# Storing keys and values once, and turning a chunk's third and fourth key page together

## The chip, the cores and the metric

The kernel runs on one core of one Trainium2 chip. The metric is the device time of one execution in microseconds (us); lower is better.

## The reference

The reference is one inference step of a hybrid decoder layer. One input projection `z = rms_norm(x) @ w_in` feeds three token mixers: forgetting attention (branch A, 8 heads of 64), gated linear attention (branch B) and a short gated convolution (branch C). They are merged and projected back. A prompt of 2048 rows and a sample group of 8 sequences of 8 rows share the weights, and each sample sequence also attends to 8192 cached rows in pages of 128. Besides `y`, the keys and the values of branch A are outputs themselves. Cut to what matters here:

```
qa, ka, va, ... = split_columns(z)                    # ka, va: 512 columns each
k_all = concat(k_past, ka); v_all = concat(v_past, va)  # k_past = cache_k[page_table]
ya = fox_attention(qa, k_all, v_all, cum_f[offset:], cum_f, q_pos, k_pos)   # softmax(q.k*scale + decay) @ v
return out, ka, va, logf, ...
```

## The kernel before

The program is four stages in a row: `project` (0 to about 1870 us), `attend_prompt`, `attend_sample` (about 2253 to 3099 us) and `merge_and_project`. Float32 products are made from rounded high parts and remainders, so most operands exist as a `hi` and a `lo` tile.

**`project`** makes z in column blocks of 512 by row tiles of 128; there are 17 row tiles, the last with the 64 sample rows. A finished tile of 128x512 (256 KB) lies in the ring `z_sb` and is stored by `store`: to the scratch tensor z (L741), and for the blocks Z_KA and Z_VA a second time, to the outputs `k_prompt`/`k_sample` and `v_prompt`/`v_sample` (L748). SP issues all these DMAs in a fixed order. The first block made is Z_VA (0 to about 190 us). There each row tile is also normalised and turned for the later blocks, and SP does for each tile, in this order: two operands to the scratch tensor `hops` (L691), the finished z tile twice (L741, L748), the small tail columns (`store_tail`, L759, which waits for DVE's L1204), the load of a further x tile (`load_x`, L657), and further operands (L688, L691). ACT begins a tile with the squares of x (L932), which need the x load; PE turns the tile (L1402) after DVE's L1131. Z_KA is made from about 1040 us on.

**`attend_prompt`** loads Q, K and V of each head from z, the first two heads by `load_next` (L854) in `project`, the others at L1771. It also loads the sample rows of Q, K and V into the tile `tok`, three DMAs of 128 rows (L1789), of which the last 64 rows are padding that `store_pads` has written into z.

**`attend_sample`** handles the 8 sequences in 16 chunks of 4 pages each, 128 chunks in all. Two chunks are a segment. Each engine runs one loop over g = 0 to 131, and in round g it works on several chunks at once. PE: `turn(g, j)` transposes page j of the keys into one of two PSUM buffers (L2667, four transposes), `first_passes(g-1)` makes the scores (L2673, L2674), `third_pass(g-1)` adds the decay (L2693), `weigh(g-4, half)` multiplies the weights by the values (L2730, L2731, and for a new sequence L2725, L2726), and on odd g `turn_weights` transposes the exponentials (L2710). ACT copies each turned page out of PSUM as the high part (`high`, L2403), and makes the exponentials of a segment on odd g (`exp`, L2428). DVE makes the remainder (`low_keys`, L2514), which frees the PSUM buffer, and also the running maximum (L2532 to L2548), the high part of the values (`high_values`, L2520), the remainders of the weights (L2553, L2558), the accumulation (`keep`, L2566 and L2569, on even g) and a division at the end of a sequence (L2595). POOL makes the remainder of the values (L2381), and SP loads key and value pages (L2292). The two buffers are what ties the engines:

```
def turn(g, j):
    if j == 0:
        pe.wait_ge(k_loaded[g % RING], 16 * CP * (g // RING + 1))
    wait_from(pe, klo_ready, g * CP + (j - 1))
```

`klo_ready` counts the finished `low_keys`, so turn j needs the remainder of the page two turns earlier (turn 2 that of page 0, turn 3 that of page 1, and turn 1 of the next chunk that of page 3).

Of the kernel before, what the change touches and what calls it, by code (L numbers as in the profile page):

```python
# [156 lines left out]

def wait_from(eng, sem, count):

    if not isinstance(count, int) or count > 0:  # L160
        eng.wait_ge(sem, count)


def project(nc, arena, x_all, g_norm, w_main, w_tail, h_ops, z, tail_t, kv_out, g_gla, conv_w, state_conv, ext_prompt, ext_sample,
# [55 lines left out]
    def stores(u):  # L220
        b, t = OUTS[u]
        return 2 if b in (Z_KA, Z_VA) or (b == Z_CC and t == PROMPT_TILES - 1) else 1
# [81 lines left out]
    with ExitStack() as stack:  # L304
# [343 lines left out]
        def _(sp):  # L648
# [79 lines left out]
            def store(u):  # L728
# [5 lines left out]
                if b == Z_CC and t == LAST:  # L734
# [7 lines left out]
                if b in (Z_KA, Z_VA):  # L742
                    prompt, sample = kv_out[b]
                    if t < LAST:
                        dst = prompt.rearrange("l n t h d -> (l n t) (h d)")[rows, :]
                    else:
                        dst = sample.rearrange("l n t h d -> (l n t) (h d)")
                    sp.dma_start(dst, src).then_inc(done, 16)  # L748
# [94 lines left out]
            def load_next(i):  # L843
# [9 lines left out]
                src = z[b, 0:SEQ, h * HEAD_DIM:(h + 1) * HEAD_DIM].rearrange("(t p) c -> p t c", p=P)  # L853
# [738 lines left out]
def attend_prompt(nc, arena, z, y_a, cache_logf, cache_k, page_table, decay_past):  # L1592
# [28 lines left out]
    with ExitStack() as stack:  # L1621
# [135 lines left out]
        def _(sp):  # L1757
# [6 lines left out]
            def load(h):  # L1764
# [4 lines left out]
                for b, dst, done in ((Z_KA, k_of(h), k_loaded), (Z_QA, q_of(h), q_loaded), (Z_VA, v_of(h), v_loaded)):  # L1769
                    src = z[b, 0:SEQ, h * HEAD_DIM:(h + 1) * HEAD_DIM].rearrange("(t p) c -> p t c", p=P)  # L1770
# [7 lines left out]
            def begin_sample():  # L1778
# [9 lines left out]
                for i, b in enumerate((Z_QA, Z_KA, Z_VA)):  # L1788
                    sp.dma_start(arena.tok[:, i], z[b, SEQ:ROWS, :]).then_inc(arena.tok_loaded, 16)  # L1789
# [367 lines left out]
def attend_sample(nc, arena, z, cache_k, cache_v, logf, decay_past, y_a, o_gla, branch_a):  # L2157
# [24 lines left out]
    with ExitStack() as stack:  # L2182
# [210 lines left out]
        def _(act):  # L2393
# [72 lines left out]
            for g in range(G + 7):  # L2466
# [27 lines left out]
                if is_chunk(g):  # L2494
                    high(g, 2)
                if odd and is_seg(s):
                    exp(s)
                if is_chunk(g):
                    high(g, 3)
# [10 lines left out]
        def _(dve):  # L2510
# [96 lines left out]
            for g in range(G + 7):  # L2607
# [31 lines left out]
                if g == 1:  # L2639
                    dve.wait_ge(tok_loaded, 48)  # L2640
# [3 lines left out]
                if is_chunk(g):  # L2644
                    low_keys(g, 2)
                if not odd and is_seg((g - 6) // 2):
                    keep((g - 6) // 2)
                if is_chunk(g):
                    low_keys(g, 3)
# [11 lines left out]
        def _(pe):  # L2661
# [73 lines left out]
            pe.wait_ge(tok_loaded, 48)  # L2735
# [6 lines left out]
            for g in range(G + 4):  # L2742
# [15 lines left out]
                if is_chunk(g):  # L2758
                    turn(g, 2)
                if is_chunk(g - 4):  # L2760
                    weigh(g - 4, 0)
                if is_chunk(g):
                    turn(g, 3)
# [409 lines left out]
def build(nc, a, o):  # L3173
# [14 lines left out]
    with ExitStack() as stack:  # L3188
        arena = Arena(nc, stack)
        project(nc, arena, a["x_all"], a["g_norm"], a["w_main"], a["w_tail"], h_ops, z, tail_t,  # L3190
# [55 lines left out]
```

## Time and profile before

| what | value |
| --- | --- |
| runs | 3643.61, 3643.92, 3645.72 us |
| median | 3643.92 us |
| profiled execution, its own time | 3641.52 us |
| its span | 3639.8 us |
| PE busy | 3415.4 us (94%) |
| DVE busy | 2193.9 us (60%) |
| ACT busy | 1797.8 us (49%) |
| POOL busy | 1653.6 us (45%) |
| DMA | 818.82 MB, mean 225 GB/s |

The profiled execution took 1.7 us more than its span, and 2.4 us less than the median. PE is TensorE's matmuls, DVE is VectorE, ACT is ScalarE, POOL is GpSimd, SP is SyncE; a `q` behind an engine's name is its queue, on which it issues DMAs. The busy times are averages over the stages, so a stage is read from its own stretch.

### The profile page before, as it was taken

To read this page: it belongs to the slowest core of one execution; us is meant where nothing else is said; L and a number is where in the kernel's file an instruction comes from. 1 tells how busy PE (TensorE), PEld (TensorE's weight loads), DVE (VectorE), ACT (ScalarE), POOL (GpSimd) and SP (SyncE) were. 2 spreads that over 40 slices of the span, in tenths; PEclk is the share of its full clock that TensorE was granted. 3 is DMA by queue.
4 is the path that set the end of the run, shared out by engine and by line. 5 is a ranking of instruction groups with operands and counts; after the bars stand their busy time and mean duration, and the time that the engine had idled before them with its cause. 6 is when DMAs were issued, how large, how long until landed. Compare 5 with 4: busy or idle time off the path is not lost. (4 is left out here: it accounts for less than half of the span.)

```text
span 3639.8 us, 55125 instructions
## 1 busy us (share of the span) xinstructions
PE 3415.4 (94%) x17143; PEld 2675.7 (74%) x17143; DVE 2193.9 (60%) x3609; ACT 1797.8 (49%) x3707; POOL 1653.6 (45%) x1238
## 2 busy tenths in 40 slices
PE   7899999999999999997998998999999999899999
PEld 6678888777787778885666665777777776688787
DVE  4425456767665655554766663788888887544432
ACT  4411222544424464635676676777777776311222
POOL 1411314153535452211777775777777777222100
PEclk9999999999999999997999999999999999999999
DMA  7878787877888887885011113999999999544322
GB/s 269 321 231 287 211 281 235 300 254 247 277 304 295 269 264 239 260 233 167 13 36 47 30 42 109 318 331 333 331 330 336 334 333 314 194 159 159 136 93 78
DMA packets 430936, 818.82 MB, mean 225 GB/s; under 512 B 98449, under 2 KB 119865, under 8 KB 430670
## 3 DMA queue, kind: packets, MB, share of 16 engines
q1 hardware_dynamic: 418518, 808.32, 66.9%
q10 hardware_dynamic: 11584, 5.13, 0.5%
q8 instruction: 142, 2.33, 0.3%
q0 software_dynamic: 576, 2.10, 0.2%
q14 instruction: 116, 0.95, 0.1%
HBM read 674.12 MB, written 141.32 MB: 224 GB/s over the span
## 5 line engine op out<-in xcount | busy, mean ns | idle before, releaser
L1460 PE MATMUL prj_z_ps<-prj_w_hi,prj_h_ring 128*128 128x512 f32 x1792 | 725.7, 405 | 11.8 <-DMA prj_h_ring<-hops_scratch 7.2
L2381 POOL TENSOR_TENSOR sa_v_lo<-sa_v_raw,sa_v_hi 128x1024 fp32r<-128x1024 f32 x256 | 608.6, 2400 | 218.3 <-DVE sa_v_hi L2520 217.8
L1462 PE MATMUL prj_z_ps<-prj_w_hi,prj_h_ring 128*128 128x512 f32 x1792 | 704.9, 393 | 0.0
L1461 PE MATMUL prj_z_ps<-prj_w_lo,prj_h_ring 128*128 128x512 f32 x1792 | 703.3, 392 | 0.0
L1877 POOL TENSOR_TENSOR pa_p_lo<-pa_probs,pa_p_hi 128x512 fp32r<-128x512 f32 (+1 forms) x320 | 367.2, 1162 | 161.7 <-ACT pa_p_hi L1890 144.8
L2514 DVE TENSOR_TENSOR sa_kT_lo<-sa_t_ps,sa_kT_hi 128x512 fp32r<-128x512 f32 x512 | 345.3, 686 | 138.2 <-ACT sa_kT_hi L2403 134.9
L1460 PEld LDWEIGHTS prj_z_ps<-prj_w_hi,prj_h_ring 128*128 128x128 f32 x1792 | 340.4, 190 | 80.1 <-issue 8.0
L1462 PEld LDWEIGHTS prj_z_ps<-prj_w_hi,prj_h_ring 128*128 128x128 f32 x1792 | 339.3, 189 | 75.3
L1461 PEld LDWEIGHTS prj_z_ps<-prj_w_lo,prj_h_ring 128*128 128x128 f32 x1792 | 340.6, 190 | 66.7
L2403 ACT CAST sa_kT_hi<-sa_t_ps 128x512 fp32r<-128x512 f32 x512 | 291.6, 590 | 126.2 <-PE sa_t_ps L2667 119.1
L2667 PE MATMUL sa_t_ps<-arena_ident,arena_k_raw 128*128 128x128 f32 x2048 | 301.3, 278 | 26.7 <-DVE sa_kT_lo L2514 18.3
L2667 PEld LDWEIGHTS sa_t_ps<-arena_ident,arena_k_raw 128*128 128x128 f32 x2048 | 241.2, 141 | 107.3 <-DVE sa_kT_lo L2514 33.5
L589 POOL TENSOR_TENSOR prj_dist<-prj_cum 128x256 f32<-128x256 f32 x132 | 98.4, 746 | 380.5 <-DVE prj_cum L1256 380.5
L1919 ACT ACTIVATE pa_probs<-pa_st_ps 128x512 f32<-128x512 f32 (+1 forms) x320 | 171.1, 535 | 149.6 <-PE pa_st_ps L2124 72.6
L2014 DVE TENSOR_REDUCE pa_part_max<-pa_max_ps 128x1 f32<-128x512 f32 (+2 forms) x320 | 182.8, 603 | 103.1 <-PE pa_max_ps L2102 83.4
L1175 DVE TENSOR_TENSOR prj_z_sb<-prj_z_ps,prj_xy 128x512 f32<-128x512 f32 x192 | 132.3, 689 | 185.1 <-PE prj_z_ps L1462 183.9
L2730 PE MATMUL sa_o_ps<-sa_v_hi,sa_p_both 128*128 128x512 f32 x512 | 215.0, 420 | 9.0 <-POOL sa_v_lo L2381 5.9
L2673 PE MATMUL sa_s_ps<-sa_kT_hi,sa_q_both 128*128 128x512 f32 x512 | 212.6, 415 | 0.0
L597 POOL TENSOR_TENSOR prj_kE<-prj_kT,prj_dec 128x256 f32<-128x256 f32 x115 | 90.8, 790 | 254.6 <-ACT prj_dec L1049 197.3
L2731 PE MATMUL sa_o_ps<-sa_v_lo,sa_p_both 128*64 128x512 f32 x512 | 203.7, 398 | 0.0
L2674 PE MATMUL sa_s_ps<-sa_kT_lo,sa_q_both 128*64 128x512 f32 x512 | 202.2, 395 | 0.0
L2850 POOL TENSOR_TENSOR mo_merged<-mo_merged,arena_mg 128x1024 f32<-128x1024 f32 x34 | 81.8, 2406 | 243.6 <-DVE arena_mg L3052 243.6
(422 smaller groups left out, 7349.6 us busy)
## 6 DMA issues: line engine op xcount, KB each, us to landing
prj_h_ring<-hops_scratch SPq DMA_DIRECT2D x448, 512.0 KB, 4.6
arena_k_raw<-in_cache_k_dram SPq DMA_DIRECT2D x512, 256.0 KB, 4.1
sa_v_raw<-in_cache_v_dram SPq DMA_DIRECT2D x512, 256.0 KB, 4.3
z_scratch<-prj_z_sb SPq DMA_DIRECT2D x256, 256.0 KB, 5.4
prj_raw<-in_w_main_dram SPq DMA_DIRECT2D x104, 256.0 KB, 5.9
arena_mg<-z_scratch SPq DMA_DIRECT2D x51, 512.0 KB, 4.7
hops_scratch<-prj_h_ring SPq DMA_DIRECT2D x32, 512.0 KB, 5.8
arena_cu<-extp_scratch SPq DMA_DIRECT2D x48, 256.0 KB
```

What stands on the lines that cost most here:

```text
L1460: pe.matmul(out, h[:, 0, k], hi, start=(k == 0), stop=False)
L1461: pe.matmul(out, h[:, 0, k], lo, start=False, stop=False)
L1462: mm = pe.matmul(out, h[:, 1, k], hi, start=False, stop=(k == HK - 1))
L1877: pool.tensor_tensor(p_lo[:, s % P_RING, 0:w], probs[:, s % P_RING, 0:w], p_hi[:, s % P_RING, 0:w].bitcast(F32), ALU.subtract).then_inc(pl ...
L2381: pool.tensor_tensor(v_lo[:, w % 2, at], v_raw[:, w % RING, at], v_hi[:, w % 2, at].bitcast(F32), ALU.subtract).then_inc(vlo_ready, 1)
L2403: act.copy(kT_hi[:, g % 2, :, j * PAGE:(j + 1) * PAGE], heads_of(t_ps[:, j % 2])).then_inc(khi_ready, 1)
L2514: dve.tensor_tensor(kT_lo[:, g % 2, :, at], heads_of(t_ps[:, j % 2]), kT_hi[:, g % 2, :, at].bitcast(F32), ALU.subtract).then_inc(klo_read ...
L2667: mm = pe.transpose(t_ps[:, j % 2, pair * PAGE:(pair + 1) * PAGE], k_raw[:, g % RING, j, pair * P:(pair + 1) * P], ident[:])
L2673: pe.matmul(out, q, hi(pair), start=(pair == 0), stop=False, skip_group_check=True)
L2674: mm = pe.matmul(out[0:R], q[:, 0:R], lo(pair), start=False, stop=(pair == PAIRS - 1), skip_group_check=True)
L2730: pe.matmul(out, p_both[:, slot, j], v_hi[:, slot, j], start=begin, stop=False, skip_group_check=True)
L2731: mm = pe.matmul(out[0:R], p_both[:, slot, j, 0:R], v_lo[:, slot, j], start=False, stop=end, skip_group_check=True)
```

## The change

Keys and values are stored once. `store` writes a tile of Z_KA or Z_VA to the output alone, 34 DMAs fewer (17 tiles each), and what read these blocks from z reads the outputs: the K and V loads of prompt attention, and the sample rows. The rows of padding still come from z, so `tok` is loaded by six DMAs of 64 rows in place of three of 128, and the two waits for it count to 96.

In sample attention, turn 3 follows turn 2 directly on PE, ahead of `weigh(g-4, 0)`. ACT's `high(g, 3)` stands ahead of `exp`, and DVE's `low_keys(g, 3)` ahead of `keep`. Lines after L155 of the kernel are 4 later in `project` and 1 or 2 later after it.

```diff
+def kv_rows(tensors):
+    return [x.rearrange("l n t h d -> (l n t) (h d)") for x in tensors]
...
     def stores(u):
         b, t = OUTS[u]
-        return 2 if b in (Z_KA, Z_VA) or (b == Z_CC and t == PROMPT_TILES - 1) else 1
+        return 2 if b == Z_CC and t == PROMPT_TILES - 1 else 1
...
-                if b == Z_CC and t == LAST:
+                if b in (Z_KA, Z_VA):
+                    prompt, sample = kv_rows(kv_out[b])
+                    sp.dma_start(prompt[rows, :] if t < LAST else sample, src).then_inc(done, 16)
+                elif b == Z_CC and t == LAST:
...
                 else:
                     sp.dma_start(z[b, rows, :], src).then_inc(done, 16)
-                if b in (Z_KA, Z_VA):
-                    prompt, sample = kv_out[b]
-                    if t < LAST:
-                        dst = prompt.rearrange("l n t h d -> (l n t) (h d)")[rows, :]
-                    else:
-                        dst = sample.rearrange("l n t h d -> (l n t) (h d)")
-                    sp.dma_start(dst, src).then_inc(done, 16)
...
-                src = z[b, 0:SEQ, h * HEAD_DIM:(h + 1) * HEAD_DIM].rearrange("(t p) c -> p t c", p=P)
+                src = (kv_rows(kv_out[b])[0] if b in kv_out else z[b])[0:SEQ, h * HEAD_DIM:(h + 1) * HEAD_DIM].rearrange("(t p) c -> p t c", p=P)
...
                 for i, b in enumerate((Z_QA, Z_KA, Z_VA)):
-                    sp.dma_start(arena.tok[:, i], z[b, SEQ:ROWS, :]).then_inc(arena.tok_loaded, 16)
+                    tokens = kv_rows(kv_out[b])[1] if b in kv_out else z[b, SEQ:SEQ + SAMPLE, :]
+                    sp.dma_start(arena.tok[0:SAMPLE, i], tokens).then_inc(arena.tok_loaded, 16)
+                    sp.dma_start(arena.tok[SAMPLE:P, i], z[b, SEQ + SAMPLE:ROWS, :]).then_inc(arena.tok_loaded, 16)
...
                 if is_chunk(g):
                     high(g, 2)
+                    high(g, 3)
                 if odd and is_seg(s):
                     exp(s)
-                if is_chunk(g):
-                    high(g, 3)
...
-                    dve.wait_ge(tok_loaded, 48)
+                    dve.wait_ge(tok_loaded, 96)
...
                 if is_chunk(g):
                     low_keys(g, 2)
+                    low_keys(g, 3)
                 if not odd and is_seg((g - 6) // 2):
                     keep((g - 6) // 2)
-                if is_chunk(g):
-                    low_keys(g, 3)
...
-            pe.wait_ge(tok_loaded, 48)
+            pe.wait_ge(tok_loaded, 96)
...
                 if is_chunk(g):
                     turn(g, 2)
+                    turn(g, 3)
                 if is_chunk(g - 4):
                     weigh(g - 4, 0)
-                if is_chunk(g):
-                    turn(g, 3)
                 if is_chunk(g - 1):
                     third_pass(g - 1)
```

SP's queue in `project`, one row tile of the first block, from the operand stores to the load of the next x tile; `fourth` and `third` are the operands, and the kernel before stands first:

```order
L691 DMA hops_scratch<-prj_early_fourth 128x1024 [waits prj_lo_ready]
L691 DMA hops_scratch<-prj_early_third 128x1024 [waits prj_lo_ready]
L741 DMA z_scratch<-prj_z_sb 128x512 [waits prj_act_evicted]
L748 DMA out_dram<-prj_z_sb 128x512
L759 DMA tail_scratch<-prj_early_tail_sb 24x128 [waits prj_tail_ready]
L657 DMA arena_x_in<-in_x_all_dram 128x1024 [waits prj_summed,prj_turned]
```

With the change:

```order
L695 DMA hops_scratch<-prj_early_fourth 128x1024 [waits prj_lo_ready]
L695 DMA hops_scratch<-prj_early_third 128x1024 [waits prj_lo_ready]
L740 DMA out_dram<-prj_z_sb 128x512 [waits prj_act_evicted]
L759 DMA tail_scratch<-prj_early_tail_sb 24x128 [waits prj_tail_ready]
L661 DMA arena_x_in<-in_x_all_dram 128x1024 [waits prj_summed,prj_turned]
```

The store to z is gone, and the one store that is left carries the wait for the finished tile.

PE in `attend_sample`, the second half of a chunk's round, before; `sa_t_ps` holds turned pages, `sa_o_ps` the products with the values:

```order
L2667 MATMUL sa_t_ps<-arena_ident,arena_k_raw 128x128 x4
L2730 MATMUL sa_o_ps<-sa_v_hi,sa_p_both 128x512
L2731 MATMUL sa_o_ps<-sa_v_lo,sa_p_both 64x512
L2730 MATMUL sa_o_ps<-sa_v_hi,sa_p_both 128x512
L2731 MATMUL sa_o_ps<-sa_v_lo,sa_p_both 64x512
L2667 MATMUL sa_t_ps<-arena_ident,arena_k_raw 128x128 x4
L2693 MATMUL sa_s_ps<-sa_addend,sa_lift_r 128x512
L2730 MATMUL sa_o_ps<-sa_v_hi,sa_p_both 128x512
L2731 MATMUL sa_o_ps<-sa_v_lo,sa_p_both 64x512
L2730 MATMUL sa_o_ps<-sa_v_hi,sa_p_both 128x512
L2731 MATMUL sa_o_ps<-sa_v_lo,sa_p_both 64x512
```

With the change:

```order
L2667 MATMUL sa_t_ps<-arena_ident,arena_k_raw 128x128 x8
L2730 MATMUL sa_o_ps<-sa_v_hi,sa_p_both 128x512
L2731 MATMUL sa_o_ps<-sa_v_lo,sa_p_both 64x512
L2730 MATMUL sa_o_ps<-sa_v_hi,sa_p_both 128x512
L2731 MATMUL sa_o_ps<-sa_v_lo,sa_p_both 64x512
L2693 MATMUL sa_s_ps<-sa_addend,sa_lift_r 128x512
L2730 MATMUL sa_o_ps<-sa_v_hi,sa_p_both 128x512
L2731 MATMUL sa_o_ps<-sa_v_lo,sa_p_both 64x512
L2730 MATMUL sa_o_ps<-sa_v_hi,sa_p_both 128x512
L2731 MATMUL sa_o_ps<-sa_v_lo,sa_p_both 64x512
```

The two groups of four transposes now stand together (x8) ahead of the products.

DVE in `attend_sample`, from the third page of an even chunk to the values of the odd chunk behind it, before; L2514 is `low_keys`, L2569 `keep`:

```order
L2514 TENSOR_TENSOR sa_kT_lo<-sa_t_ps,sa_kT_hi 128x4x128
L2569 SCALAR_TENSOR_TENSOR sa_o_acc<-sa_o_acc,sa_alpha,sa_o_ps 128x512
L2514 TENSOR_TENSOR sa_kT_lo<-sa_t_ps,sa_kT_hi 128x4x128
L2532 TENSOR_REDUCE sa_low_max<-sa_scores 128x1
L2514 TENSOR_TENSOR sa_kT_lo<-sa_t_ps,sa_kT_hi 128x4x128
L2538 COPY sa_low_swap<-sa_low_max 64x1 x2
L2514 TENSOR_TENSOR sa_kT_lo<-sa_t_ps,sa_kT_hi 128x4x128
L2548 SCALAR_TENSOR_TENSOR sa_neg_max<-sa_low_max,sa_low_swap,sa_neg_max 128x1
L2520 CAST sa_v_hi<-sa_v_raw 128x2048
```

With the change:

```order
L2515 TENSOR_TENSOR sa_kT_lo<-sa_t_ps,sa_kT_hi 128x4x128 x2
L2570 SCALAR_TENSOR_TENSOR sa_o_acc<-sa_o_acc,sa_alpha,sa_o_ps 128x512
L2533 TENSOR_REDUCE sa_low_max<-sa_scores 128x1
L2515 TENSOR_TENSOR sa_kT_lo<-sa_t_ps,sa_kT_hi 128x4x128
L2539 COPY sa_low_swap<-sa_low_max 64x1 x2
L2515 TENSOR_TENSOR sa_kT_lo<-sa_t_ps,sa_kT_hi 128x4x128
L2549 SCALAR_TENSOR_TENSOR sa_neg_max<-sa_low_max,sa_low_swap,sa_neg_max 128x1
L2521 CAST sa_v_hi<-sa_v_raw 128x2048
```

The remainder of page 3 moved ahead of `keep`; the rows behind it stand as they stood.

## Rows read from the trace of the kernel before

**Rows 1.** Stretches in us: busy us (instructions) of each engine, TensorE clock, DMA share, GB/s.
```profile
97.00:165.00 68.00, 56.51 (x292) 46.78 (x293) 30.86 (x52) 31.50 (x68) 30.98 (x25) 0.88 0.88 316
1000.00:1100.00 100.00, 100.00 (x468) 82.35 (x468) 63.78 (x107) 23.80 (x54) 40.34 (x39) 1.00 0.88 313
```

**Rows 2.** SP's queue, a tile near 70 us: start, us, engine, line, out<-in.
```profile
70.70 0.43 SPq L748 DMA_DIRECT2D out_dram<-prj_z_sb  x1
71.76 0.32 SPq L759 DMA_DIRECT2D tail_scratch<-prj_early_tail_sb  x1
```

**Rows 3.** SP's queue, a tile near 155 us.
```profile
153.35 0.69 SPq L741 DMA_DIRECT2D z_scratch<-prj_z_sb  x1
154.08 1.08 SPq L748 DMA_DIRECT2D out_dram<-prj_z_sb  x1
155.21 0.65 SPq L759 DMA_DIRECT2D tail_scratch<-prj_early_tail_sb  x1
155.96 0.53 SPq L657 DMA_DIRECT2D arena_x_in<-in_x_all_dram  x1
```

**Rows 4.** ACT's timeline in that tile; the bracket: idle before, and releaser.
```profile
148.72 1.06 ACT L932 ACTIVATE prj_early_junk<-arena_x_in 128x1024 bf16<-128x1024 f32 x1 [5.87 <-DMA arena_x_in<-in_x_all_dram]
```

**Rows 5.** DVE's timeline in that tile: the last step of the tail.
```profile
153.90 0.28 DVE L1204 TENSOR_TENSOR prj_early_tail_sb<-prj_o_ps,prj_early_tail_sb 24x128 f32<-24x128 f32 x1
```

**Rows 6.** PE's waits before L1402, 104 to 166 us: releaser, us, times.
```profile
  DVE prj_early_fourth L1131: 11.3, 6
```

**Rows 7.** Loads of the sample tokens, L1789: duration ns min/median/max, first and last start.
```profile
L1789 SPq DMA_DIRECT2D arena_tok<-z_scratch x3: 418/432/474, 2184.9 to 2185.8; - x3
```

**Rows 8.** PE's waits, 2270 to 3070 us: us in total, times, longest.
```profile
PE sa_t_ps L2667 <- DVE sa_kT_lo L2514: 17.1, 22, 1.4
PE sa_t_ps L2667 <- DMA arena_k_raw<-in_cache_k_dram: 4.7, 9, 1.6
PE sa_o_ps L2725 <- DVE sa_pn_both L2558: 3.5, 8, 0.5
```

**Rows 9.** PE's timeline, chunks 3, 4, 6 and 7 of one sequence.
```profile
2791.66 0.60 PE L2667 MATMUL sa_t_ps<-arena_ident,arena_k_raw 128*128 128x128 f32 x4
2792.02 0.48 PE L2730 MATMUL sa_o_ps<-sa_v_hi,sa_p_both 128*128 128x512 f32 x1
...
2799.19 0.47 PE L2725 MATMUL sa_o_ps<-sa_vn_hi,sa_pn_both 64*128 64x512 f32 x1 [0.46 <-DVE sa_pn_both L2558]
...
2812.87 0.66 PE L2667 MATMUL sa_t_ps<-arena_ident,arena_k_raw 128*128 128x128 f32 x4 [1.41 <-DVE sa_kT_lo L2514]
2813.80 0.50 PE L2730 MATMUL sa_o_ps<-sa_v_hi,sa_p_both 128*128 128x512 f32 x1 [0.27 <-DVE sa_p_both L2553]
...
2820.43 0.66 PE L2667 MATMUL sa_t_ps<-arena_ident,arena_k_raw 128*128 128x128 f32 x4 [0.86 <-DVE sa_kT_lo L2514]
```

**Rows 10.** DVE's timeline, chunks 3, 4, 6, 7 and 8.
```profile
2791.75 0.69 DVE L2514 TENSOR_TENSOR sa_kT_lo<-sa_t_ps,sa_kT_hi 128x512 fp32r<-128x512 f32 x1
...
2796.86 1.29 DVE L2514 TENSOR_TENSOR sa_kT_lo<-sa_t_ps,sa_kT_hi 128x512 fp32r<-128x512 f32 x2 [0.54 <-ACT sa_kT_hi L2403]
...
2812.14 1.27 DVE L2514 TENSOR_TENSOR sa_kT_lo<-sa_t_ps,sa_kT_hi 128x512 fp32r<-128x512 f32 x2
...
2820.76 0.69 DVE L2514 TENSOR_TENSOR sa_kT_lo<-sa_t_ps,sa_kT_hi 128x512 fp32r<-128x512 f32 x1
...
2829.80 0.68 DVE L2514 TENSOR_TENSOR sa_kT_lo<-sa_t_ps,sa_kT_hi 128x512 fp32r<-128x512 f32 x1
```

**Rows 11.** PE's timeline, chunk 9: turns 0 and 1, and the transposes of the exponentials.
```profile
2829.58 0.60 PE L2667 MATMUL sa_t_ps<-arena_ident,arena_k_raw 128*128 128x128 f32 x4
2830.54 0.66 PE L2667 MATMUL sa_t_ps<-arena_ident,arena_k_raw 128*128 128x128 f32 x4 [0.36 <-DVE sa_kT_lo L2514]
...
2835.81 0.60 PE L2710 MATMUL sa_p_ps<-arena_ident,sa_probs 128*128 128x128 f32 x4
```

**Rows 12.** ACT's timeline, chunk 9: the exponentials.
```profile
2834.16 0.72 ACT L2428 ACTIVATE sa_probs<-sa_scores,sa_neg_max 128x512 f32<-128x512 f32 x1
```

More of the change, by code:

```diff
@@ L1588, in _, with attend_prompt @@
                     forget(FORGET_STEP[u])
-def attend_prompt(nc, arena, z, y_a, cache_logf, cache_k, page_table, decay_past):
+def attend_prompt(nc, arena, z, kv_out, y_a, cache_logf, cache_k, page_table, decay_past):
     T = PROMPT_TILES
@@ L1769, in load @@
                 for b, dst, done in ((Z_KA, k_of(h), k_loaded), (Z_QA, q_of(h), q_loaded), (Z_VA, v_of(h), v_loaded)):
-                    src = z[b, 0:SEQ, h * HEAD_DIM:(h + 1) * HEAD_DIM].rearrange("(t p) c -> p t c", p=P)
+                    src = (kv_rows(kv_out[b])[0] if b in kv_out else z[b])[0:SEQ, h * HEAD_DIM:(h + 1) * HEAD_DIM].rearrange("(t p) c -> p t c", p=P)
                     sp.dma_start(dst[:, :, 0:HEAD_DIM], src).then_inc(done[slot_of(h)], 16)
@@ L3189, in build @@
         arena = Arena(nc, stack)
+        kv_out = {Z_KA: (o["k_prompt"], o["k_sample"]), Z_VA: (o["v_prompt"], o["v_sample"])}
         project(nc, arena, a["x_all"], a["g_norm"], a["w_main"], a["w_tail"], h_ops, z, tail_t,
-                {Z_KA: (o["k_prompt"], o["k_sample"]), Z_VA: (o["v_prompt"], o["v_sample"])}, a["g_gla"], a["conv_w"],
+                kv_out, a["g_gla"], a["conv_w"],
                 a["state_conv"], ext_prompt, ext_sample, o["conv_prompt"], o["conv_sample"], y_c,
@@ L3194, in build @@
                 a["b_forget"], logf, o["logf_prompt"], o["logf_sample"])
-        attend_prompt(nc, arena, z, y_a, a["cache_logf"], a["cache_k"], a["page_table"], decay_past)
+        attend_prompt(nc, arena, z, kv_out, y_a, a["cache_logf"], a["cache_k"], a["page_table"], decay_past)
         attend_sample(nc, arena, z, a["cache_k"], a["cache_v"], logf, decay_past, y_a, o_gla, a["w_branch_a"])
```

## The prediction

> **What bounds the kernel now.** PE is busy 94% of the span, so a saving counts only where PE stands still, and I looked for those places in the stretches that the change touches.
>
> Busy times by stretch come first [rows 1]. From 97 to 165 us, while the block Z_VA is made, PE works 56.5 of 68 us at a granted clock of 0.88 of full speed. From 1000 to 1100 us, in which Z_KA is made, PE is busy 100.00 of 100.00 us. So the removed stores can pay in the first stretch and not in the second.
>
> PE's waits in front of L1402 in that stretch come next [rows 6]: six, 11.3 us together, for DVE's L1131. SP's queue shows what lies behind them [rows 3]: z store at 153.35 (0.69 us), output store at 154.08 (1.08), tail store at 155.21 (0.65), and only then the next x load, at 155.96. ACT had stood 5.87 us waiting for such an x tile before its squares L932 [rows 4]. L932 begins the row tile's chain up to L1131, so the loop runs x load, ACT, DVE, PE, stores, next x load, and SP's issues are part of it. Earlier it is different [rows 2]: the output store at 70.70 takes 0.43 us, and the tail store starts at 71.76, 0.63 us after its end. There the wait for the tail hides it.
>
> For sample attention I read PE's list of waits [rows 8]: 17.1 us in 22 waits for DVE's remainders (`low_keys`) in front of a turn, 4.7 us in nine for key pages, 3.5 us in eight for DVE's L2558. PE's timeline places them by chunk of a sequence [rows 9, 11], and DVE's shows what ran then [rows 10].
>
> **Keys and values stored once.** 34 DMAs go, 17 in each block. For Z_KA I count nothing: PE has no idle time to give back. The first nine tiles of Z_VA also give nothing, by the 0.63 us above; if that cover shrank, a tile would win at most the 0.43.
>
> In the tiles from about 100 us on, the one store left takes the z store's place, 153.35 to 154.04 by its 0.69 us. The tail store then waits for DVE's L1204, which ends at 154.18 [rows 5], and starts there, not at 155.21: about 1.0 us sooner [rows 3]. Next late is the tail itself. The next x load moves by as much, and the loop with it. After the first of the six waits, five tiles can profit: 5 x 1.0 = 5 us.
>
> The bounds: the output store took 1.08 us here against 0.43 earlier [rows 2, 3]. If the extra 0.65 is a full queue that whatever comes next must sit through, a tile wins 1.0 - 0.65, or 1.6 us in all. By the Trainium skill's "Perfetto Trace Analysis", section "DMA Instruction - HWDGE", the profiled length of an issue spans the generation of its descriptors, and a DMA engine may start early on a full buffer; a wait there would pass to the next issue, and the gain would be that 1.6. The upper bound is all the idle time of L1402, 11.3 us [rows 6]. I take 5: the tail store's own 0.65 us is above its early 0.32 [rows 2] too, so some of the delay is inherited, but the removed 256 KB also leave the queue, which at the stretch's 316 GB/s [rows 1] is 0.8 us of transfer.
>
> The sample rows cost three more issues of about 0.43 us [rows 7], 1.3 us of SP's time that ends before 2188 us, and PE uses them in the stage from 2253 us on. Nothing, and without that cover 1.3 us. The heads' K and V loads keep their number and size and read another tensor: nothing either way.
>
> **Turn 3 directly behind turn 2.** PE has the same instructions in another order, so only waits change. Four transposes take 0.36 us to the next start (2791.66 to 2792.02) [rows 9]. Three kinds of places:
>
> Holes that turn 3 now fills. In chunk 4, PE waits 0.46 us behind turn 2 for L2558 [rows 9]; page 1's remainder is done by 2798.15 [rows 10], so turn 3 fits in and 0.36 us is saved later. Eight such waits [rows 8]: 2.8 us. In chunk 6, turn 2 starts at 2812.87 and the products at 2813.80; turn 3 must wait for the remainders that end at 2813.41 [rows 10], runs at 2813.47 and is through at 2813.83. That does in 0.96 us what took 0.93 + 0.36: 0.33 x 7 = 2.3 us. The 1.41 us in front of it, behind DVE's division, stay.
>
> New waits. Turn 3 now needs page 1's remainder 0.36 us after turn 2 starts. In chunk 3, turn 2 starts at 2791.66, that remainder ends at 2792.44 [rows 9, 10]: 2792.44 - 2792.02 = 0.42 us lost, x 7 = 2.9 us. In chunk 7, 2820.76 + 0.69 = 2821.45 against 2820.79: 0.66 x 7 = 4.6 us lost. Queued behind turn 3 are the products, the third pass and the next chunk's turns.
>
> Waits that shrink. In odd chunks turn 1 waits for page 3's remainder, which ran behind `keep`: in chunk 9 it ends at 2830.48 and turn 1 starts at 2830.54, 0.96 us after turn 0, where 0.36 would do [rows 10, 11]. With `low_keys(g, 3)` ahead of `keep` that is up to 0.6; I take 0.55 x 7 = 3.8 us. In the other odd chunks the hole is too small to be listed; I take 1.3 us, with 0 and 3.8 as bounds.
>
> Chunk 7's delay gives the keys of chunk 10 more time: of the 4.7 us of key waits [rows 8] I let 1.5 go. `keep` one remainder later, and ACT's `exp` one copy later, cost nothing: the exponentials end by 2834.88, 0.93 us before PE's L2710 at 2835.81 [rows 11, 12], and one copy moves past them. Without that cover it would be a few tenths per segment.
>
> Sum for the sample part: 2.8 + 2.3 - 2.9 - 4.6 + 3.8 + 1.3 + 1.5 = 3.2 us. Bounds: a gain of 9 (no new wait in chunk 7, other odd chunks at their bound), a loss of 4 (holes not filled, new waits paid in full).
>
> **The sum.** 5 + 3.2 = 8.2 us. The profiled execution took 3641.5 us, which gives 3633.3; it lies 2.4 us under the median of 3643.9, and against that the forecast is **3635.7 us**. About 0.2%, 7.3 us, is what a measurement can tell from no change, so this is just faster, and half a dozen terms of two to five us decide it.
>
> **The rivals.**
>
> *The clock follows.* The clock of 0.88 [rows 1] means that TensorE spent (1 - 0.88) / 0.5 = 24% of 68 us, 16 us, at 1.2 in place of 2.4 GHz, so about 8 us of work would go away at full clock. Shorter gaps may leave it at 2.4 GHz. The Trainium skill's "TensorE: Matmul & The Clock Gate", section "HAM oscillation", says that idle gaps between bursts of matmuls throw the clock back to its lower level; by that rule this rival would come about, and the trace agrees in so far as the stretch with the gaps has 0.88 and the one without has 1.00 [rows 1]. The first part then gains its bound, 11 us, and with 3 for the second that is 3630; with 9 for the second, 3624. Against it: the x loop, not PE's work, sets the tile's time.
>
> *Sample attention stays pinned.* Page loads, POOL's remainders of the values and the new waits form a loop of their own: PE already waits 4.7 us for keys [rows 8], and a PE that runs ahead waits there. Then only 5 us go: 3639.
>
> *The queue is what is slow.* The next issue inherits the wait, 1.6 us remain, and the sample part gives nothing: 3642.
>
> *Slower: turn 3 waits in every odd chunk.* Page 1's remainder stands behind a chain on DVE that the change leaves as it was, and if turns 0 to 2 come sooner, turn 3 only meets it sooner. At 0.42 us in seven odd chunks of eight and 0.66 in chunk 7, it costs (7 x 0.42 + 0.66) x 8 = 28.8 us, against 5 + 2.8 + 2.3 + 3.8 + 1.3 = 15.2 of gains: 13.6 slower, 3657. It decides once about half the odd chunks are hit, that is, where page 1's remainder ends over 0.36 us after turn 2's start. Against it: only in chunks 3 and 7 do the rows read show DVE that late.
>
> **How the numbers follow.** The forecast gets 0.48, the clock 0.17, the pinned stage 0.17, the queue 0.10, slower 0.08. Two thirds of the forecast's chance and all of the clock's lie over 0.2% below the median: 0.32 + 0.17, rounded to 0.50 faster. The rest of the forecast, the pinned stage and the queue are within 0.2%: 0.42. The range goes from 3624, the clock with the second part's bound, to 3643, just above the queue's case; left out are the slower rival and tails.
>
> **What would show it.** Right: between 100 and 165 us the tail store follows L1204 at once, the x load comes about 1 us sooner, and the idle time of L1402 falls from 11.3 to about 6; in chunk 4 no wait for L2558 is left, chunk 9's turn 1 follows turn 0 without a wait, and PE's waits for `low_keys` move to turn 3 in chunks 3 and 7. Wrong: the store that is left takes over 1 us, the x load does not move, or `low_keys` waits of PE grow well beyond 17 us.

## The result, and the profile after

The changed kernel's runs took 3617.05, 3620.64 and 3626.44 us, and a fourth, disturbed one 6800.45 us; the reported median of all four is 3623.54 us, and the middle of the three is 3620.64. The kernel before, with one more run beside these, has a median of 3644.82 us. The ratio is 0.9934, with a 95% interval of 0.9921 to 0.9948: 19 to 29 us faster, and 24 in the middle. The forecast of 3635.7 us was 8 us of gain, and the result lies just outside the range. The profiled execution took 3617.05 us against 3641.52 before, 24.5 us less.

Where it went is best read by one and the same PE instruction in both traces, counted from the start. The 1000th is 3.4 us sooner (246.45 against 249.84 us), the 10,000th, near the end of prompt attention, 6.1 us sooner (2206.22 against 2212.32), the 15,000th, behind sample attention, 24.4 us sooner (3141.90 against 3166.32). So three quarters of it came in sample attention, of which 3.2 us had been expected.

The page's first lines:

```profile
span 3615.3 us, 55094 instructions
PE 3403.7 (94%) x17143; PEld 2676.8 (74%) x17143; DVE 2172.5 (60%) x3609; ACT 1787.4 (49%) x3707; POOL 1658.8 (46%) x1238
```

The stretches of the first block and of sample attention (columns as in [rows 1]):

```profile
97.00:165.00 68.00, 56.13 (x306) 46.39 (x305) 31.78 (x54) 32.62 (x70) 31.14 (x25) 0.93 0.87 316
2248.00:3075.00 827.00, 797.67 (x4586) 603.14 (x4584) 669.62 (x1172) 583.97 (x1244) 627.41 (x298) 0.98 0.96 331
```

In the first block the granted clock is 0.93 in this trace, against 0.88 [rows 1]. SP's queue in one of its tiles, in answer to [rows 3]:

```profile
150.97 0.61 SPq L740 DMA_DIRECT2D out_dram<-prj_z_sb  x1
151.82 0.96 SPq L759 DMA_DIRECT2D tail_scratch<-prj_early_tail_sb  x1
152.88 0.56 SPq L661 DMA_DIRECT2D arena_x_in<-in_x_all_dram  x1
```

The last step of the tail on DVE, in answer to [rows 5], and PE's waits in front of L1402 between 104 and 166 us, in answer to [rows 6]:

```profile
151.51 0.28 DVE L1204 TENSOR_TENSOR prj_early_tail_sb<-prj_o_ps,prj_early_tail_sb 24x128 f32<-24x128 f32 x1
```

```profile
  DVE prj_early_fourth L1131: 11.9, 6
```

The tail store starts 0.03 us after L1204's end (151.79), as forecast. But its own issue now takes 0.96 us, not 0.65, so the x load goes out 1.09 us after that end against 1.78 before [rows 3, 5]: 0.69 us sooner, not 1.0. The loop did not shrink by as much: from the load near 108 us to the one near 155 the x loads come every 11.46 us, against 11.83 before, 0.37 us less per tile. PE's idle time in front of L1402 did not fall to 6 us, and that the clock rose is not shown. In the five traces whose first block is as before (the kernel before and runs 2, 3, 5 and 6 below) the clock of this stretch is 0.88 to 0.93 and that idle time 11.3 to 13.9 us; in the four with the stores made once and SP's order kept (the changed kernel and runs 1, 4 and 8) they are 0.90 to 0.94 and 10.9 to 12.6 us.

PE's waits in sample attention (us, times, longest), in answer to [rows 8]; the window is moved by the time gained:

```profile
PE sa_t_ps L2667 <- DVE sa_kT_lo L2515: 10.0, 22, 1.3
PE sa_t_ps L2667 <- DMA arena_k_raw<-in_cache_k_dram: 6.4, 17, 1.0
PE sa_x_ps L2708 <- ACT sa_probs L2430: 1.4, 1, 1.4
```

The wait for L2558 is gone, the waits for `low_keys` fell from 17.1 to 10.0 us, and those for key pages rose from 4.7 to 6.4. PE's timeline of the same sequence, chunks 3, 4, 6 and 7, in answer to [rows 9]:

```profile
2772.27 0.64 PE L2667 MATMUL sa_t_ps<-arena_ident,arena_k_raw 128*128 128x128 f32 x4
2773.34 0.66 PE L2667 MATMUL sa_t_ps<-arena_ident,arena_k_raw 128*128 128x128 f32 x4 [0.43 <-DVE sa_kT_lo L2515]
...
2779.41 1.03 PE L2667 MATMUL sa_t_ps<-arena_ident,arena_k_raw 128*128 128x128 f32 x8
2780.47 0.46 PE L2725 MATMUL sa_o_ps<-sa_vn_hi,sa_pn_both 64*128 64x512 f32 x1
...
2792.09 1.04 PE L2667 MATMUL sa_t_ps<-arena_ident,arena_k_raw 128*128 128x128 f32 x8
2792.89 0.48 PE L2730 MATMUL sa_o_ps<-sa_v_hi,sa_p_both 128*128 128x512 f32 x1
...
2799.73 0.66 PE L2667 MATMUL sa_t_ps<-arena_ident,arena_k_raw 128*128 128x128 f32 x4 [0.43 <-DVE sa_kT_lo L2515]
```

In chunk 3, turn 3 starts at 2773.34, 1.07 us after turn 2, and waits 0.43 us; in chunk 7 it waits 0.43 us too. In chunk 4 the two turns run on, and L2725 follows with no wait. In chunk 6, turns 2 and 3 run as one group with no wait in front: **the 1.41 us that PE stood there before are gone, and the forecast had left them in place.** The 0.43 us in chunks 3 and 7 are PE's idle time. Against chunk 4, where turn 3 starts 0.43 us after turn 2, turn 3 is 0.64 and 0.65 us late there.

The distance from the start of turn 0 in one chunk to that in the next, each chunk's mean over the sequences, shows what that is worth (worked out from the starts of L2667; the last line is turn 0 of chunk 0 of the first sequence to that of the last chunk of all). The columns to the right are experiments told of below:

| chunk | before | changed | PE's order only | ACT's and DVE's only | before, POOL later | changed, POOL sooner |
| --- | --- | --- | --- | --- | --- | --- |
| 3 | 6.58 | 6.90 | 6.95 | 6.81 | 6.58 | 6.96 |
| 4 | 7.04 | 6.61 | 6.61 | 7.05 | 7.03 | 6.61 |
| 6 | 7.74 | 6.06 | 6.10 | 7.36 | 6.50 | 7.18 |
| 7 | 6.92 | 7.19 | 7.23 | 7.38 | 6.98 | 7.38 |
| 9 | 6.67 | 6.18 | 6.53 | 6.61 | 6.89 | 6.18 |
| all | 814.3 | 795.7 | 801.1 | 826.0 | 809.0 | 807.3 |

Chunk 6 gives 1.68 x 8 = 13.4 of the stage's 18.6 us. Some 1.5 of these are a chance of the trace before: one sequence took 9.30 us there, with the granted clock at 0.63 from 2711 to 2715 us, where the other six behind a division took 7.74 to 7.87. What stood in the chunk was DVE's division (L2595, now L2596). Its durations in ns (min/median/max) before, and then with the change:

```profile
L2595 DVE SCALAR_TENSOR_TENSOR sa_o_sb<-sa_o_acc,sa_recip,sa_o_low x8: 744/2840/2929, 2397.4 to 3101.6; 64x512 f32<-64x512 f32 x8
```

```profile
L2596 DVE SCALAR_TENSOR_TENSOR sa_o_sb<-sa_o_acc,sa_recip,sa_o_low x8: 744/1032/2786, 2389.8 to 3076.8; 64x512 f32<-64x512 f32 x8
```

The same instruction on the same shape takes 2840 ns before and 1032 after; 744 is the last one's, with POOL idle. DVE's and POOL's timelines around chunk 5 show why. Before, the high parts of the values (L2520) of two chunks, the division, and POOL's pairs of subtractions (x2):

```profile
2798.86 1.20 DVE L2520 CAST sa_v_hi<-sa_v_raw 128x2048 fp32r<-128x2048 f32 x1
...
2805.53 1.24 DVE L2520 CAST sa_v_hi<-sa_v_raw 128x2048 fp32r<-128x2048 f32 x1
...
2809.37 2.85 DVE L2595 SCALAR_TENSOR_TENSOR sa_o_sb<-sa_o_acc,sa_recip,sa_o_low 64x512 f32<-64x512 f32 x1 [0.70 <-ACT sa_o_low L2452]
```

```profile
2800.14 4.75 POOL L2381 TENSOR_TENSOR sa_v_lo<-sa_v_raw,sa_v_hi 128x1024 fp32r<-128x1024 f32 x2 [1.68 <-DVE sa_v_hi L2520]
...
2806.92 4.75 POOL L2381 TENSOR_TENSOR sa_v_lo<-sa_v_raw,sa_v_hi 128x1024 fp32r<-128x1024 f32 x2
```

With the change:

```profile
2780.14 1.21 DVE L2521 CAST sa_v_hi<-sa_v_raw 128x2048 fp32r<-128x2048 f32 x1
...
2786.35 1.22 DVE L2521 CAST sa_v_hi<-sa_v_raw 128x2048 fp32r<-128x2048 f32 x1
...
2790.16 1.05 DVE L2596 SCALAR_TENSOR_TENSOR sa_o_sb<-sa_o_acc,sa_recip,sa_o_low 64x512 f32<-64x512 f32 x1 [1.40 <-ACT sa_o_low L2454]
```

```profile
2781.42 4.76 POOL L2383 TENSOR_TENSOR sa_v_lo<-sa_v_raw,sa_v_hi 128x1024 fp32r<-128x1024 f32 x2 [2.11 <-DVE sa_v_hi L2521]
...
2788.29 5.19 POOL L2383 TENSOR_TENSOR sa_v_lo<-sa_v_raw,sa_v_hi 128x1024 fp32r<-128x1024 f32 x2
```

Half of POOL's pair of 4.75 us is 2.37. Before, the pair starts at 2806.92, its second subtraction so at 2809.29, and the division comes at 2809.37, just behind it: it ends at 2812.22, 0.55 us after the pair's end. With the change the pair starts at 2788.29, its first subtraction ends at 2790.66, and the division comes at 2790.16, ahead of that: it ends at 2791.21, again 0.55 us after. Now POOL's second subtraction has to wait: its pair takes 5.19 us. So a division of 0.74 us waits until POOL's running instruction is done, and half a microsecond decides whether that is the first of the pair or the second. By the Trainium skill's "SBUF - State Buffer", section "SBUF: two separate sides", DVE and GpSimd share a pair of ports under an exclusive lock, taken by a DVE operation with two SBUF inputs too, where the GpSimd operation reads SBUF, and held for a whole instruction. The traces agree: in all 13 of them, whether the division takes 0.91 or 2.95 us, the seven that meet POOL end 0.54 to 0.55 us after the end of the subtraction that they met. The forecast weighed neither POOL nor that rule at this place.

What moved the half microsecond: between the two L2520 lie 6.67 us before and 6.21 after, since chunk 4 became shorter by its filled hole. POOL's pair, with the casts of the next sequence's queries in between, comes 6.78 and 6.87 us after the pair before it. So the pair began 0.15 us behind L2520's end before (2806.77), and begins 0.72 us behind it now (2787.57), while the division follows that end by 2.60 and 2.59 us. What holds the pair back is one of the casts, 0.20 us long by itself, which in both kernels lasts until L2520 (now L2521) is done. In the sequence shown it is, before, the last of the four, and the pair follows at once; with the change it is the first, and three casts still stand ahead of the pair. The two casts, before and with the change:

```profile
2805.63 1.21 POOL L2374 CAST sa_q_both<-sa_qT_lo 64x32 fp32r<-64x32 f32 x1
```

```profile
2786.34 1.29 POOL L2376 CAST sa_q_both<-sa_qT_hi 64x32 fp32r<-64x32 f32 x1 [0.16 <-POOL sa_v_lo L2383]
```

The changed kernel's own seventh division bears this out. There are no casts ahead of it, since no further sequence follows. The pair then starts 0.07 us after L2521's end, and the division takes 2.79 us:

```profile
2988.35 4.76 POOL L2383 TENSOR_TENSOR sa_v_lo<-sa_v_raw,sa_v_hi 128x1024 fp32r<-128x1024 f32 x2 [1.48 <-DVE sa_v_hi L2521]
```

```profile
2990.87 2.79 DVE L2596 SCALAR_TENSOR_TENSOR sa_o_sb<-sa_o_acc,sa_recip,sa_o_low 64x512 f32<-64x512 f32 x1 [1.40 <-ACT sa_o_low L2454]
```

Chunk 6 of that sequence takes 7.43 us, against 5.81 to 5.95 in the six before it. So the theory of the experiments is that the timing of the division against POOL's pair, its phase, carries most of the gain; the rival is that turning pages 2 and 3 together removes the wait by itself.

### The profile page after: what moved, and what is told of

The parts are those of the page before. It is cut to its first block and busy times, and to the rows that moved or that the text cites. A ratio compares the mean times of both kernels' runs of the same rounds, so it can differ in the third digit from the quotient of the medians.

```text
span 3615.3 us, 55094 instructions
## 1 busy us (share of the span) xinstructions
PE 3403.7 (94%) x17143; PEld 2676.8 (74%) x17143; DVE 2172.5 (60%) x3609; ACT 1787.4 (49%) x3707; POOL 1658.8 (46%) x1238
## 5 line engine op out<-in xcount | busy, mean ns | idle before, releaser
L2515 DVE TENSOR_TENSOR sa_kT_lo<-sa_t_ps,sa_kT_hi 128x512 fp32r<-128x512 f32 x512 | 334.6, 683 | 124.5 <-ACT sa_kT_hi L2405 121.1
L2405 ACT CAST sa_kT_hi<-sa_t_ps 128x512 fp32r<-128x512 f32 x512 | 277.8, 594 | 88.8 <-PE sa_t_ps L2667 85.7
L2667 PE MATMUL sa_t_ps<-arena_ident,arena_k_raw 128*128 128x128 f32 x2048 | 275.3, 277 | 20.6 <-DVE sa_kT_lo L2515 11.2
L2667 PEld LDWEIGHTS sa_t_ps<-arena_ident,arena_k_raw 128*128 128x128 f32 x2048 | 233.1, 141 | 74.2 <-DMA arena_k_raw<-in_cache_k_dram 22.0
```

Source lines behind the costliest of these rows:

```text
L2405: act.copy(kT_hi[:, g % 2, :, j * PAGE:(j + 1) * PAGE], heads_of(t_ps[:, j % 2])).then_inc(khi_ready, 1)
L2515: dve.tensor_tensor(kT_lo[:, g % 2, :, at], heads_of(t_ps[:, j % 2]), kT_hi[:, g % 2, :, at].bitcast(F32), ALU.subtract).then_inc(klo_read ...
L2667: mm = pe.transpose(t_ps[:, j % 2, pair * PAGE:(pair + 1) * PAGE], k_raw[:, g % RING, j, pair * P:(pair + 1) * P], ident[:])
```

## The experiments

Each ran beside the kernel before on one chip; the intervals are of the ratio to it.

**1. The stores alone.** Against the changed kernel, sample attention as before:

```diff
                 if is_chunk(g):
                     turn(g, 2)
-                    turn(g, 3)
                 if is_chunk(g - 4):
                     weigh(g - 4, 0)
+                if is_chunk(g):
+                    turn(g, 3)
...
                     high(g, 2)
-                    high(g, 3)
                 if odd and is_seg(s):
                     exp(s)
+                if is_chunk(g):
+                    high(g, 3)
...
                     low_keys(g, 2)
-                    low_keys(g, 3)
                 if not odd and is_seg((g - 6) // 2):
                     keep((g - 6) // 2)
+                if is_chunk(g):
+                    low_keys(g, 3)
```

> The first part of the change alone: keys and values stored once, sample attention as before. Theory (the division on DVE and its phase against POOL carry most of the gain): 3.2 us from the first block of project, up to 2 more from the two small steps later, and nothing in sample attention: 4 to 6 us below the kernel before, about 3639; the division stays at 2.8 us. Rival (the stores move the whole timeline and with it the phase in sample attention): 10 us or more below before, with the division near 1.0 us.

Measured: 3639.22 us against 3644.52, ratio 0.9986 (0.9977 to 0.9995), 5.3 us. The stage takes 815.3 us, as before, and the division 2.8 to 2.95 us in seven sequences. The theory holds. The profiled execution took 3643.28 us, 4 us above this run's median, so its trace does not show where the 5 us lie.

**2. The order alone.** Both stores stay; against the kernel before it is the same three moves the other way round.

> The second part alone: the order of turn 3, high 3 and low_keys 3, with both stores left in. Theory: 16 to 19 us below before, about 3626, with the division near 1.0 us in most sequences and chunk 6 about 1.7 us shorter. Rival: the gain of chunk 6 needs both parts, and then this run gains 3 to 8 us only.

Measured: 3629.79 against 3644.52, ratio 0.9962 (0.9949 to 0.9976), 14.7 us. The division takes 0.91 to 1.12 us in six sequences and 2.75 in the seventh; the stage takes 801.0 us. The two parts add up to 5.3 + 14.7 = 20.0, within the 19 to 29 us of the whole. The theory gave 16 to 19, a little high against 14.7 but within the interval (9 to 19 us); the rival falls.

**3. The kernel before, POOL later.** Nothing of the change; POOL makes each cast of the queries twice:

```diff
                         pool.tensor_copy(dst, src[part, :, toks].bitcast(F32)).then_inc(q_placed, 1)
-                    pool.wait_ge(q_placed, 4 * n + 2 * (hh + 1))
+                    pool.wait_ge(q_placed, 8 * n + 4 * hh + 2)
+                    for c0, src in ((0, qT_hi), (R, qT_lo)):
+                        at = c0 + hh * DEC_SEQ
+                        dst = q_of(n)[part].rearrange("p (c x) -> p c x", x=TURN)[:, :, at:at + DEC_SEQ]
+                        pool.tensor_copy(dst, src[part, :, toks].bitcast(F32)).then_inc(q_placed, 1)
+                    pool.wait_ge(q_placed, 8 * n + 4 * (hh + 1))
...
-                pe.wait_ge(q_placed, 4 * (n + 1))
+                pe.wait_ge(q_placed, 8 * (n + 1))
```

> The kernel before, with nothing of the change, but POOL casts each piece of the queries twice (the same values to the same place), so that its subtraction of the values in chunk 5 begins 0.8 to 1.0 us later. Theory (the division waits for POOL's instruction that is running, so it matters whether it comes before or after the second one begins): the division falls from 2.85 to about 1.4 us, PE's wait of 1.41 us before turn 2 in chunk 6 goes, 8 to 11 us below before, though POOL has more work. Rival (the reordering itself removes the wait): no gain, or 1 us slower.

Measured: 3636.74 against 3644.52, ratio 0.9977 (0.9966 to 0.9987), 7.8 us faster with more work. The division and POOL's pairs around it:

```profile
2808.22 1.31 DVE L2600 SCALAR_TENSOR_TENSOR sa_o_sb<-sa_o_acc,sa_recip,sa_o_low 64x512 f32<-64x512 f32 x1 [0.70 <-ACT sa_o_low L2457]
```

```profile
2798.96 4.76 POOL L2386 TENSOR_TENSOR sa_v_lo<-sa_v_raw,sa_v_hi 128x1024 fp32r<-128x1024 f32 x2 [1.68 <-DVE sa_v_hi L2525]
...
2806.59 5.19 POOL L2386 TENSOR_TENSOR sa_v_lo<-sa_v_raw,sa_v_hi 128x1024 fp32r<-128x1024 f32 x2
```

The pair starts 7.63 us after the one before it, and the division, at 2808.22, comes 0.75 us ahead of the first subtraction's end. Chunk 6 fell from 7.74 to 6.50 us, and nothing else in the table moved as much. The division takes 1.30 to 1.47 us in six sequences and 2.75 in the seventh, which has no casts. The theory gave about 1.4 and 8 to 11 us; the rival falls. This shows the cause by itself: the wait goes though no turn was moved.

**4. The changed kernel, POOL sooner.** The casts go to another chunk, so that POOL is free when L2521 ends:

```diff
-                if c == 2 and 1 <= n < DEC_BATCH - 1:
+                if c == 4 and 1 <= n < DEC_BATCH - 1:
                     place(n + 1)
```

> The changed kernel, but POOL casts the next sequence's queries two chunks later, so that nothing stands ahead of its subtraction of the values in chunk 5, which begins 0.6 us sooner. Theory: the division again comes after the second subtraction has begun and takes 2.7 us or more, chunk 6 grows by about 1.6 us, and the kernel is 9 to 12 us slower than the changed one, about 3632. Rival (the reordering itself removes the wait): as fast as the changed kernel, within 3 us.

Measured: 3631.96, ratio 0.9971 (0.9958 to 0.9983) against 0.9934 (0.9921 to 0.9948) for the changed kernel: by the ratios some 13 us given back, and the intervals don't meet. The division, POOL's pairs, and PE's turn in chunk 6:

```profile
2800.51 2.79 DVE L2596 SCALAR_TENSOR_TENSOR sa_o_sb<-sa_o_acc,sa_recip,sa_o_low 64x512 f32<-64x512 f32 x1 [1.40 <-ACT sa_o_low L2454]
```

```profile
2791.77 4.77 POOL L2383 TENSOR_TENSOR sa_v_lo<-sa_v_raw,sa_v_hi 128x1024 fp32r<-128x1024 f32 x2 [2.10 <-DVE sa_v_hi L2521]
2797.99 4.76 POOL L2383 TENSOR_TENSOR sa_v_lo<-sa_v_raw,sa_v_hi 128x1024 fp32r<-128x1024 f32 x2 [1.45 <-DVE sa_v_hi L2521]
```

```profile
2803.95 1.25 PE L2667 MATMUL sa_t_ps<-arena_ident,arena_k_raw 128*128 128x128 f32 x8 [1.34 <-DVE sa_kT_lo L2515]
```

The division comes 2.52 us after its pair's start, too late again, and PE stands 1.34 us in front of turn 2. Chunk 6 grew from 6.06 to 7.18 us. The theory gave 9 to 12 us, and the rival falls.

**5. PE's order alone.** Of the three moves only that of `turn(g, 3)`:

```diff
                 if is_chunk(g):
                     turn(g, 2)
+                    turn(g, 3)
                 if is_chunk(g - 4):
                     weigh(g - 4, 0)
-                if is_chunk(g):
-                    turn(g, 3)
```

> The kernel before with PE's new order alone (turn 3 directly behind turn 2); ACT and DVE keep their old order. Theory: the hole of chunk 4 is filled, which brings the values' high parts of chunk 5 sooner and POOL later against them, so the division still meets POOL's first subtraction and takes about 1.0 us; the waits of turn 1 in odd chunks stay. 8 to 12 us below before, about 3634. Rival (ACT's and DVE's order is what moves the division): 0 to 3 us below.

Measured: 3631.63 against 3643.47, ratio 0.9970 (0.9958 to 0.9982), 11.8 us. Chunk 4 has its 6.61 us, the division takes 0.95 to 1.12 us in six sequences, and chunk 9 gained only 0.14 of its 0.49 us. So PE's move, which fills the hole in chunk 4, is enough to move the phase: the two L2520 ahead of the division lie 6.2 us apart, as with the whole change.

**6. ACT's and DVE's order alone.** Their two moves, with `turn(g, 3)` in its old place:

```diff
                     high(g, 2)
+                    high(g, 3)
                 if odd and is_seg(s):
                     exp(s)
-                if is_chunk(g):
-                    high(g, 3)
...
                     low_keys(g, 2)
+                    low_keys(g, 3)
                 if not odd and is_seg((g - 6) // 2):
                     keep((g - 6) // 2)
-                if is_chunk(g):
-                    low_keys(g, 3)
```

> The kernel before with the new order of ACT and DVE alone (high 3 ahead of exp, low_keys 3 ahead of keep); PE turns page 3 where it did. Theory: turn 1 in chunk 9 loses its wait, chunk 4 keeps its hole of 0.46 us, and the division stays at 2.8 us: 2 to 6 us below before, about 3640. Rival (ACT's and DVE's order is what moves the division): 12 us or more below.

Measured: 3653.72 against 3643.47, ratio 1.0032 (1.0020 to 1.0044), 10 us slower. Both theories missed it. PE's waits tell why:

```profile
PE sa_p_ps L2708 <- ACT sa_probs L2428: 12.3, 54, 0.2
PE sa_o_ps L2723 <- DVE sa_pn_both L2557: 3.7, 8, 0.5
```

PE waits 12.3 us in 54 places for the exponentials, a wait that its list before doesn't have for L2710. `exp` now stands behind `high(g, 3)`, and that waits for a turn that PE still makes late; the cover of 0.93 us [rows 11, 12] is used up. In the whole change page 3 is turned early, and the cover holds. The division stayed long, as the theory had it, though with 2.28 to 2.39 us not at 2.8.

**7. The x load first.** The changed kernel, with SP's queue in the first block in another order:

```diff
+                    if u + 4 < TILES:
+                        load_x(u + 4)
                     store_finals(u + 1)
                     store_tail(u)
-                    if u + 4 < TILES:
-                        load_x(u + 4)
```

> The changed kernel, but SP issues the load of the next x tile ahead of the z store and the tail store of the same round. Theory (SP's queue ahead of the x load sets the pace of the first block): the load comes 1.5 to 2 us sooner in each of the last five tiles, 4 to 8 us below the changed kernel, about 3617. Rival (the transfers themselves, at a DMA share near 0.9, set the pace): within 2 us of the changed kernel.

Measured: 3607.40 against 3643.47, ratio 0.9904 (0.9889 to 0.9919), some 11 us beyond the changed kernel by the ratios. SP's queue and the stretch from 97 to 165 us:

```profile
105.05 0.33 SPq L695 DMA_DIRECT2D hops_scratch<-prj_early_third  x1
105.47 0.56 SPq L661 DMA_DIRECT2D arena_x_in<-in_x_all_dram  x1
106.07 1.14 SPq L740 DMA_DIRECT2D out_dram<-prj_z_sb  x1
107.25 0.60 SPq L759 DMA_DIRECT2D tail_scratch<-prj_early_tail_sb  x1
```

```profile
97.00:165.00 68.00, 62.15 (x358) 52.15 (x357) 32.24 (x56) 32.82 (x70) 34.68 (x27) 1.00 0.94 354
```

The x load stands 0.1 us behind the operand's store, and the long issues now follow it. PE's clock is 1.00 and it is busy 62.15 of 68 us, against 0.93 and 56.13. The 1000th PE instruction comes 16.5 us sooner than in the changed kernel's profile, twice what was expected, since the tiles from 75 us on gain too, and the clock follows; 13.4 us of it are left at the 15,000th. That confirms the loop through SP's queue that the first part's price was built on. But not all of it is the length of issues: up to 97 us the changed kernel's x load goes out 0.4 to 0.9 us after L1204's end, because the tail store ahead of it waits for that; here the x load goes out ahead of that wait as well.

**8. The result stores spread.** ACT issues two of the eight in each of chunks 6 to 9:

```diff
-                if c == 6 and 1 <= n <= DEC_BATCH:
-                    finish(n - 1)
+                if 6 <= c < 10 and 1 <= n < DEC_BATCH:
+                    finish(n - 1, range(2 * (c - 6), 2 * (c - 5)))
+                if c == 6 and n == DEC_BATCH:
+                    finish(n - 1, range(HEADS))
```

> The changed kernel, but ACT issues the eight stores of a sequence's result two in each of chunks 6 to 9, not eight in chunk 6. Theory: chunk 7, in which ACT's copies wait 2.4 us behind these issues, shrinks from 7.2 to about 6.4 us in seven sequences, about 4 to 6 us below the changed kernel, 3618. Rival (chunk 7 is held by page 1's remainder on DVE): chunk 7 stays at 7 us, no gain.

Measured: 3620.85, ratio 0.9940 (0.9927 to 0.9954), which can't be told from the changed kernel's 0.9934. Chunk 7 did fall, from 7.19 to 6.47 us, so ACT's issues held it; but chunk 8 rose from 5.85 to 6.33 and PE's waits for key pages from 6.4 to 11.5 us:

```profile
PE sa_t_ps L2669 <- DMA arena_k_raw<-in_cache_k_dram: 11.5, 20, 1.2
```

**9. The kernel before with the x load first.** The same move as in 7, both stores kept.

> The kernel before, with both stores, but the x load ahead of them in SP's queue. Theory (the second store costs time because it stands ahead of the x load, not because of its bytes): nearly all that the same move gave the changed kernel, 16 us, plus what the first part alone gave, 5 us: 17 to 22 us below before, about 3625. Rival (the 256 KB themselves slow the transfers): 12 us below or less.

Measured: 3625.95 against 3644.04, ratio 0.9949 (0.9936 to 0.9963), 18.1 us. Its 1000th PE instruction comes 2.1 us later than in run 7 (232.05 against 229.91 us). What the second store still costs once it is not ahead of the x load is not told by that: runs 7, 10 and 11, with one and the same `project`, have 229.91 to 231.93 us. The theory holds, and the rival falls.

**10 and 11. Versions that go further.** To run 7, DVE makes page 1's remainder ahead of the two small copies (10), and the spread stores are added (11):

```diff
+                if is_chunk(g):
+                    low_keys(g, 1)
                 if odd and is_seg(s):
                     swap(s)
-                if is_chunk(g):
-                    low_keys(g, 1)
```

> The changed kernel with the x load first, and DVE makes page 1's remainder ahead of the two small copies of the running maximum. Theory (turn 3 waits for page 1's remainder in chunks 3 and 7): these chunks lose 0.3 us each, 3 to 5 us below the kernel with the x load first, about 3603. Rival (other waits take their place): within 2 us of it, 3607.

> As the run before it, and ACT's eight result stores spread over chunks 6 to 9. Theory: another 2 to 4 us, about 3600. Rival (chunk 8 gives back what chunk 7 gains): no difference.

Measured: 3603.08 and 3602.61 against 3644.04, ratio 0.9888 (0.9873 to 0.9903) for both. Chunk 3 fell from 7.02 in run 7 to 6.61 us and chunk 7 from 7.21 to 6.83, so turn 3 did wait for that remainder. Chunk 7 is 6.42 in run 11, and chunk 8 gives it back (6.34 against 5.93). Both beat the kernel before and the changed one by more than the interval. Run 7's interval (0.9889 to 0.9919) overlaps theirs, so that they are faster than run 7 is seen in these chunks and not shown by the times.

## Why the prediction was wrong

The direction was right, and the first part in its size; the sample part was 3.2 us by the forecast and 14.7 us alone on the chip. The sum for the sample part was also added up wrong: 2.8 + 2.3 - 2.9 - 4.6 + 3.8 + 1.3 + 1.5 is 4.2, not 3.2, so the forecast's own terms give 3634.7 us, and with its bound of 9 corrected to about 10 the range would begin near 3623, still above the 3620.64 us of the middle run.

- **The step that failed** is the sentence on chunk 6: "The 1.41 us in front of it, behind DVE's division, stay." I took the division's 2.85 us for work. It is 0.74 us of work and a wait for POOL's running instruction, and the forecast's own gain in chunk 4 moved it ahead of POOL's second one. Runs 3 and 4 show it from both sides, 7.8 us won and some 13 us lost with no turn moved. Chunk 6 gave 13.4 us. Run 3's 1.24 x 8 = 9.9 us hold the 1.5 us of the one slow sequence before, so 8.4 are the division's; the remaining 3.5 fit the hole that turn 3 fills, priced at 2.3.
- Chunk 4: forecast 2.8 us; measured (7.04 - 6.61) x 8 = 3.4, and the wait for L2558 is gone. Right.
- Chunk 3: forecast a loss of 2.9; measured (6.90 - 6.58) x 8 = 2.6. Right, and run 10 wins it back.
- Chunk 7: forecast a loss of 4.6; measured (7.19 - 6.92) x 8 = 2.2. Turn 3 starts 0.65 us late, as forecast; but turn 2 comes 2.6 to 2.8 us after turn 1 in six of the seven sequences, where it mostly took 2.96 before, and the chunk lost less than the wait.
- Chunk 9: forecast 3.8; measured (6.67 - 6.18) x 8 = 3.9. Right. The other odd chunks, forecast at 1.3, gained 6.5 us, and the even ones not named lost 4.0.
- Key pages: I let 1.5 us of these waits go; they grew by 1.7.
- ACT's and DVE's moves at no cost: right for the whole change, and run 6 shows that the cover hangs on PE's move, which I had not said.
- The stores: forecast 5 us, measured 5.3 (run 1, interval 2 to 8). The tail store inherited 0.31 us of the long issue (0.96 against 0.65), so the x load came 0.69 us sooner after L1204 and not 1.0, between forecast and rival; and the loop, which was to move by as much, shrank by 0.37 us per tile. So the total fits better than its working, and where the rest of the gain lies stays open. The 3.4 us by 250 us and the 2.7 more up to 2206 us are of one pair of traces: the 1000th PE instruction comes at 249.8 to 253.5 us in the five traces with the first block as before and at 246.5 to 250.4 in the four with the stores made once, 2.7 us apart in the mean, and at the 10,000th the means are 3.7 us apart. The sign that I named, an idle time of L1402 of about 6 us, did not come: it is 11.9.
- The rival of the clock gave 3624 to 3630, close to the result, but by another way: in the first block the change gained 3.4 us, not 11, and no rise of the clock is shown; being close was luck. Run 7 shows that this gain can be had.
- The rival on the slower side did not come about: turn 3 waits where DVE's chain was seen to be late, in chunks 3 and 7.

## What to carry to other kernels

When a DVE operation with two SBUF inputs takes several times what its size asks for, look at what POOL is running at that moment, and count its length as a wait: any change upstream that shifts the two by half a microsecond can give or take it. In a queue that issues in order, a load on which a loop hangs belongs ahead of stores that nobody waits for; removing a store gave 5 us here, and moving the load gave 18. Moves of one step on several engines are one change: ACT's and DVE's without PE's made this kernel 10 us slower.

## What had not been expected of the hardware

An instruction of 744 ns took 2.28 to 2.95 us when it came while POOL had just begun a subtraction of 2.4 us, and 0.91 to 1.47 us when that subtraction was near its end. It works the other way too: a cast of 0.20 us on POOL took 1.21 and 1.29 us in the two rows in which it met DVE's cast of the values. And more work on POOL, four more casts per sequence, made the program 7.8 us faster.
